# A hybrid attention layer on eight cores: attention joined to the block of the keys, latent heads beside the last threshold searches, w_up one chunk ahead

**Trace summary.** How to read it: one execution, slowest core, us unless ns; L and a number is a source line. 1 busy time by engine, 2 the same in 40 slices (tenths; PEclk the granted TensorE clock), 3 DMA queues, 4 the chain that set the end, 5 groups by cost and what they waited for, 6 DMA issues and landing times. The chain is left out here.

```text
span 2949.0 us, 44850 instructions; the slowest of 8 cores (2909.6 to 2949.0 us)
## 1 busy us (share of the span) xinstructions
PE 2495.6 (85%) x14640; PEld 1186.7 (40%) x14640; DVE 1296.5 (44%) x2565; ACT 1196.6 (41%) x1702; POOL 940.5 (32%) x1246
## 2 busy tenths in 40 slices
PE   1798989899999997009998889769999999999996
PEld 0343434343333332006765644334444444444442
DVE  4454356667585675942348832351122112112214
ACT  1212446576566665007778810332222222222223
POOL 2221323222200000010016612254455445545555
PEclk8887999999999998559999999989999999999998
DMA  9875577566544441046222189304633653464332
GB/s 192 170 143 142 140 167 179 151 165 166 125 97 90 84 97 40 2 119 203 87 88 98 77 196 209 53 19 69 98 59 58 84 88 58 63 94 73 58 58 114
DMA packets 180912, 314.85 MB, mean 107 GB/s; under 512 B 55760, under 2 KB 138064, under 8 KB 168784
## 3 DMA queue, kind: packets, MB, share of 16 engines
q0 software_dynamic: 65136, 141.63, 30.8%
q1 hardware_dynamic: 115552, 170.35, 18.3%
HBM read 396.30 MB, written 57.28 MB: 154 GB/s over the span
## 5 line engine op out<-in xcount | busy, mean ns | idle before, releaser
L2313 PE MATMUL bkT<-hmT,wu 128*128 128x512 bf16 x2048 | 446.0, 380 | 2.0 <-DVE hmT L2130 2.0
L1249 DVE TENSOR_SCALAR_CACHE_REDUCE junkI<-score,bis 128x512 uint8<-128x512 f32 (+7 forms) x144 | 376.1, 2612 | 28.6 <-POOL score L1141 12.7
L1955 POOL TENSOR_TENSOR x<-et,x 128x512 f32<-128x512 f32 x256 | 335.2, 1310 | 166.8 <-ACT et L137 166.8
L1353 PE MATMUL pmC<-wkd,xT 128*128 128x512 bf16 x1536 | 376.1, 389 | 3.9 <-ACT ki_tok L261 3.9
L1211 ACT ACTIVATE relu<-pz 128x1024 bf16<-128x1024 f32 x288 | 294.6, 1023 | 164.0 <-PE pz L1451 160.7
L1578 ACT ACTIVATE PT<-pS 128x1024 bf16<-128x1024 f32 (+3 forms) x352 | 295.5, 868 | 74.4 <-PE pS L1659 43.1
L2327 PE MATMUL bkF<-wd,aT 128*128 128x512 bf16 x1224 | 285.4, 382 | 23.7 <-POOL aT L1949 20.7
L2313 PEld LDWEIGHTS bkT<-hmT,wu 128*128 128x128 bf16 x2048 | 200.6, 98 | 244.7 <-issue 4.1
L2164 DVE TENSOR_TENSOR x<-bkF,x 128x512 f32<-128x512 f32 x153 | 105.7, 691 | 423.0 <-PE bkF L2327 423.0
L2030 ACT ACTIVATE rt<-bkT 128x512 f32<-128x512 f32 x128 | 76.4, 597 | 378.8 <-PE bkT L2313 378.8
L1949 POOL TENSOR_TENSOR aT<-rt 128x512 bf16<-128x512 f32 x128 | 132.9, 1038 | 280.8 <-ACT rt L2030 280.8
(11 more groups left out here) (250 smaller groups left out, 3238.5 us busy)
## 6 DMA issues: line engine op xcount, KB each, us to landing
xT<-xT POOLq DMA_DIRECT2D x64, 512.0 KB, 7.0
wu<-w_up POOLq DMA_DIRECT2D x16, 2048.0 KB, 21.9
wd<-w_down POOLq DMA_DIRECT2D x16, 2048.0 KB, 30.3
xk<-x_all SPq DMA_DIRECT2D x28, 1024.0 KB, 6.5
Vm_scr<-Vm_st SPq DMA_DIRECT2D x8, 1032.0 KB, 6.7
V<-Vm_scr SPq DMA_DIRECT2D x8, 1032.0 KB, 7.5
V<-Vd_scr SPq DMA_DIRECT2D x8, 1032.0 KB, 7.4
xh<-xq SPq DMA_DIRECT2D x16, 512.0 KB, 32.6
```

What stands on the lines that cost most here:

```text
L1249: dve.tensor_scalar(out=junk_t[:, 0:n], in0=sc[:, 0:n], scalar1=bs[:, 3:4], scalar2=0.0, op0=ALU.is_ge, op1=ALU.add, accum_out=bs[:, 4:5]) ...
L1353: i = pe.matmul(pc_r[m % 3][:, 0:n], lhsT=x[:, c, :], rhs=w[:, c, :], start=c == 0, stop=c == 15)
L1955: pool.tensor_tensor(out=xs, in0=et_r[e % 2][:], in1=xs, op=ALU.add).then_inc(p_dx, 1)
L2313: i = pe.matmul(pu_r[k % 3][:], lhsT=wu[:, c, fb * 128:(fb + 1) * 128], rhs=hmT[:, c, half * 512:(half + 1) * 512], start=c == 0, stop=c = ...
```

**Timings so far.**

| | us |
|---|---|
| median of 3 runs (2933.14 to 2954.56) | 2938.28 |
| the profiled execution | 2950.56 |
| its span, core 6, the slowest | 2949.0 |
| spans of the other cores | 2909.6 to 2938.6 |
| PE busy | 2495.6 (85%) |
| DVE busy | 1296.5 (44%) |
| ACT busy | 1196.6 (41%) |
| POOL busy | 940.5 (32%) |
| mean granted TensorE clock, core 6 | 0.931 |

**Computes.**

```python
h = rmsnorm(x, g_mix)
c_q, c_kv, k_rope, q_d, k_d, v_d, q_idx, k_idx, w_idx = split(h @ w_in)
a = mla_mixer(...)   # 8 heads: low-rank q (512) and kv (256), 128 nope + 64 shared rope dims,
                     # softmax over all keys whose 64-chunk is not later than the query's
bb = dsa_mixer(...)  # 8 heads of 128: score = sum_h w[h] * relu(q_idx[h].k_idx) over 16 index heads,
                     # the 256 best admissible keys of each query, softmax over these alone
x = x + concat([a, bb]) @ w_out
x = x + cross_attention(rmsnorm(x), rmsnorm(mem))      # 4 heads, 256 memory tokens
x = x + square(relu(rmsnorm(x) @ w_up)) @ w_down       # 2048 -> 8192 -> 2048
y = rmsnorm(x)
```

**Patch.**

1. The attention block is gone: its engine lists are appended to the key stage's ticks. Unit e of attention stands in tick TA + e, with TA = NS + 2 = 386, behind what the key stage has for that tick. `stage_end` and the waits for all stores between the two go; single waits take their place.
2. Attention's buffers lie where the key stage frees space; its score banks are pz and a pair made of psc and pmKV, its output banks the three pmC, its transposes use ptrK.
3. The planner's rates: 1.0 and 1.9 in the value stretch (0.85 and 1.15), and 1.0 for `dve` behind it (1.5). No batch is planned in units 5 to 8 of a head. All units and sums now stand before tick 362; slots 4, 5, 6 and 7 are searched in ticks 194 to 229, 243 to 284, 299 to 345 and 363 to 441, so the last ten passes of slot 7 stand beside heads 0 to 2. The first batches of slots 4, 5 and 6 stand in ticks 227, 282 and 343, those of slot 7 in 439, 440, 443 and 444.
4. All latent masks are multiplied by POOL. DVE, not POOL, clears QrP's halves, in tick NS - 6.
5. Loads: KT0, QnT and kropeT from tick 218, V0 in 372, QrP in 378, head 1 in 386; QdT and the mask (in two parts) in front of head 6's place in SP's list.
6. MLP: w_up, Relus and squares of chunk ch + 1 stand ahead of w_down and the adds of chunk ch.

The diff, cut to its core:

```diff
             elif T < NS:
-                rate, dve = 0.85, 1.15
+                rate, dve = 1.0, 1.9
             else:
-                rate, dve = 1.0, 1.5
+                rate, dve = 1.0, 1.0
...
-            if m < len(BATCHES) and BATCHES[m][0] < len(part_at) and T >= part_at[BATCHES[m][0]] + 2:
+            if m < len(BATCHES) and BATCHES[m][0] < len(part_at) and T >= part_at[BATCHES[m][0]] + 2 and not (T >= TA and 5 <= (T - TA) % NU_A <= 8):
...
+        p1 = ps(st, "pscKV", [128, 2, 512], F32)
+        psc, pkv = p1[:, 0, :], p1[:, 1, :]
+        pS_r = [pz, p1]
+        pO_r = [p[:, 0:387].rearrange("p (s d) -> p s d", s=3) for p in pc_r]
...
+        def by_pool(e):
+            return e // NU_A < 8 or e % NU_A in POOL_UNITS
...
+                for T in range(NALL):
+                    if T == NS1 + 26:
...
+                        k_load(0)
+                        sp.dma_start(out=QnT[:], in_=QnT_scr).then_inc(ld_q, 16)
+                        sp.wait_ge(pe_tr, turn_no["d", NQ - 1, 3] + 1)
+                        sp.dma_start(out=kropeT[:], in_=krT_scr).then_inc(ld_q, 16)
+                    if T == NS - 12:
...
+                        sp.dma_start(out=V_r[0][:], in_=Vm_scr[0]).then_inc(ld_kt[0], 16)
+                    if T == NS - 6:
+                        sp.wait_ge(pe_mm, 96 + lo_end)
+                        for r in range(2):
+                            sp.dma_start(out=QrP[64 * r:64 * r + 64, r, :, :], in_=QrT_scr[64 * r:64 * r + 64]).then_inc(ld_q, 16)
+                    if T == TA:
+                        sp.wait_ge(pe_mm, 96 + len(seq2))
+                        kv_load(1)
+                    hh, gi = (T - TA) // NU_A + 1, (T - TA) % NU_A
+                    if 2 <= hh < 16 and gi == 1:
+                        kv_load(hh)
...
+                def latent_mask(e):
...
+                    pool.wait_ge(a_exp, e + 1)
+                    pool.tensor_tensor(out=t, in0=t, in1=m, op=ALU.mult).then_inc(p_pm, 1)
...
+                    if T == NS - 6:
+                        dve.wait_ge(pe_mm, 96 + lo_end)
+                        for r in range(2):
+                            dve.memset(QrP[64 - 64 * r:128 - 64 * r, r, :, :], 0.0).then_inc(v_qr, 1)
...
+                        if hh == 0:
+                            pe.wait_ge(ld_q, 64)
+                            pe.wait_ge(v_qr, 2)
...
+                    e = T - TA
+                    if e == 0:
+                        for n in range(LOOK):
+                            qk(n)
+                    if e >= 0:
+                        if e + LOOK < NE:
+                            qk(e + LOOK)
+                        pv(e)
+                        if e >= NU_A and e % NU_A == 4:
+                            turn(e // NU_A - 1)
...
+                squares(0)
                 for ch in range(NCH):
-                    if 1 <= ch and ch + 1 < NCH:
-                        load_u(ch + 1)
+                    if ch + 2 < NCH:
+                        load_u(ch + 2)
+                    if 1 <= ch and ch + 1 < NCH:
                         load_d(ch + 1)
+                    if ch + 1 < NCH:
+                        squares(ch + 1)
...
+                relus(0)
+                for ch in range(NCH):
+                    if ch + 1 < NCH:
+                        relus(ch + 1)
...
+                up(0)
+                for ch in range(NCH):
+
+                    if ch + 1 < NCH:
+                        up(ch + 1)
+                    wd, aT = wd_r[ch % 2], aT_r[ch % 2]
                     pe.wait_ge(p_aT, 8 * (ch + 1))
```

More of the change, by code:

```diff
@@ L800, in build_program @@
     NS = NS1 + 3 * len(seq2)
+    TA = NS + 2
+    NALL = TA + NE
     hi_at = {t: n for n, (hi, t) in enumerate(seq2) if hi}
+    lo_end = 1 + max(n for n, (hi, t) in enumerate(seq2) if not hi)
     KB0 = [s * (s + 1) // 2 for s in range(NQ + 1)]
@@ L884, in build_program @@
     end_at = [sum_at[2 * KB0[s + 1] - 1] for s in range(NQ)]
+    assert sum_at[-1] < TA and NTICK < TA + 6 * NU_A
     turn_no = {}
-    for T in range(NTICK):
+    for T in range(NALL + 1):
         g, i = T // 24, T % 24
@@ new lines, in pv @@
+                def pv(e):
+                    hh, gi = e // NU_A, e % NU_A
+                    V = V_r[hh % 2]
+                    P = PT_r[e % 8][:].rearrange("p a n -> p (a n)")
+                    if e == 0:
+                        pe.wait_ge(a_vd, len(seq2))
+                    if by_pool(e):
+                        pe.wait_ge(p_pm, pmask[e])
+                    else:
+                        pe.wait_ge(v_pm, vmask[e])
+                    for kt, s0, c0 in UNITS[gi]:
+                        for s in range(s0, NQ):
+                            if kt == 0 and hh and s in (0, 3, 6):
+                                pe.wait_ge(v_o, 3 * (hh - 1) + s // 3 + 1)
+                            c = c0 + 128 * (s - s0)
+                            i = pe.matmul(pO_r[s // 3][:, s % 3, :], lhsT=P[:, c:c + 128], rhs=V[:, kt, :],
+                                          start=kt == 0 and s in (0, 3, 6), stop=kt == 4 * s + 3 and s in (2, 5, 7))
+                    i.then_inc(pe_pv, 1)
@@ L1452, in _ @@
                         x.then_inc(pe_z, 1)
[L1455 to L1462, removed]
@@ L1476, in build_program @@
[L1476 to L1494, removed]
@@ L1937, in _, with squares @@
                 load_u(1)
-                for ch in range(NCH):
-                    if 1 <= ch and ch + 1 < NCH:
-                        load_u(ch + 1)
-                        load_d(ch + 1)
+                def squares(ch):
                     for fb in range(4):
@@ L2023, in _, with relus @@
                 act.wait_ge(v_hm, 2 * NQ)
-                for ch in range(NCH):
+                def relus(ch):
                     for k8 in range(8):
```

399 lines of the change are left out of this document (195 added, 204 removed).

**Outcome.** The edit saved 4.4% of the run time.

The changed kernel takes 2815.7 us (median of 2812.8, 2815.7 and 2821.3) against 2938.3 for the kernel before it: a ratio of 0.956, 95% interval 0.953 to 0.960 (these two medians alone give 0.958). The forecast was 2815 from a median of 2938, a gain of 123 us; the medians measured lie 122.6 us apart.

What follows compares the result with a forecast made beforehand. TensorE, busy 85% of the span, idles around the last threshold search and the stage border, and in the MLP for POOL's squares. Attention's 86 us and the MLP's 37 off the median 2938 give 2815 us, range 2780 to 2858.

Steps and rivals of the forecast that it cites:

- The last search starts where it did: Value stretch: TensorE waits 12, 14 and 17 us for DVE's masks; last search starts at 1183, before at 1180.57.
- QrP's zeros: Start of attention: DVE clears each half in 2.1 us, ending at 1229; TensorE waits 19 us before its first attention matmul.
- Heads 0 and 1: First latent heads beside the last search: TensorE waits 5 and 3 us for DVE's outputs; latent heads end at 1447.
- Latent masks on POOL at nothing: Latent heads: 13 us of POOL's masks a head, each with 2.5 us of cover, cost nothing; ends 0 and 79 us.
- The sparse heads at nothing: Sparse heads after the latent ones: they keep their instructions, so no change in time.
- The MLP: w_down's waits for POOL's last square in 16 chunks all go: gain 36.6 us, ends 30 and 37.
- The sum: Whole kernel: gains of 86 and 37 us, 123 off the median of 2938, give 2815 us.
- the second: Rival: DVE's lateness costs more, with outputs or batches meeting TensorE again in heads 1 to 3; 25 us, 2840; chance 0.15.
- the third: Rival: a DVE search pass holds POOL, so latent masks come late; 24 us, 2839; chance 0.05.
- the fifth: Rival: slower than before, as each of 176 latent units waits for POOL's mask; at 0.9 us each 2973; chance 0.02.
- the fourth: Rival: the MLP's order gives nothing, as another wait takes the place of the squares; 2852; chance 0.03.
- The first, that DVE's lateness costs less: Rival: in the search, no clock loss and stores in time give 17 us back, 2798; chance 0.15.

Runs made afterwards that it cites:

- e3: The changed kernel with the planner's search rate in the value stretch at 1.6 instead of 1.9: 2769.4 us, ratio 0.942.
- e12: The changed kernel with QrP's zeros, still on DVE, written as half as many 4-byte elements: 2810.7 us, ratio 0.957.
- e9: The changed kernel with POOL multiplying unit 5's mask ten times and unit 12's five times in each latent head: 2833.8 us.
- e1: The changed kernel with the MLP's old order put back, attention as changed: 2857.5 us, ratio 0.971.
- e11: The kernel before with the MLP's new order alone: 2896.5 us, ratio 0.982.

**Why the forecast held, step by step.**

- **The last search starts where it did: right in place, by errors that cancel and for a reason that goes less deep than I took it.** Forecast 370.2 us behind the start of the value stretch, measured 364.9 (801.91 to 1166.79). The first mask wait was 5.3 us, not 12: TensorE was at tick 227 at 79.2 us, not 73, as K and V of the last group are still expanded in the first ticks (17 matmuls, 5.6 us). The other two were 11.8 and 13.0 for 14 and 17. "All of the faster plan goes into waits" was true of this plan only. It was a loss in the change and not a bound: e3 started the last search 40 us earlier, by one number.
- **QrP's zeros: mis-sized.** I took 2.1 us for each half from the pace of the fold and had 3.5 from POOL's own row as the other end; it was 3.47, and 0.91 ahead of each: 8.8 for 4.2. The fold's row was the wrong neighbour: e12 shows that a memset goes by elements, 0.85 ns each in both forms. Attention started 50.1 us behind the last reduce, not 46; TensorE waited 25.4, not 19.
- **Heads 0 and 1:** 7.3 and 3.1 for 5 and 3. From the first attention matmul to head 7's end 219.1 us (1216.93 to 1436.01), forecast 218.
- **Latent masks on POOL at nothing: right**, with 3.8 us of cover (e9; 2.5 was the estimate), 428 ns in and out of the search. The Trainium skill (SBUF — State Buffer, "Who interferes with whom") has the ports locked against POOL by DVE in a 2-port mode or with two SBUF inputs, and a pass has one input; the trace agrees, 428 ns each. The threshold mask, for which the prediction allowed 1.3 us, held a pair of masks by half a microsecond.
- **The sparse heads at nothing: wrong.** "Sparse heads, projections and cross attention keep their instructions" is so, but not their order: transposes two units and a copy one unit earlier cost 7 us on core 4, of the 11.9 in that stretch. Of the other 4.9, 1.2 stand between the last head and the first projection; the rest is scattered up to w_up and was not taken apart.
- **The MLP: right in the mechanism, too small.** 36.6 us of waits and 6.6 of half clock behind them (busy time of w_down's two groups), 40.0 in e1 and 45.2 in e11. The clock was priced in the value stretch and left out here: my range for the MLP ended at 37.
- **The sum: right, with luck in it.** It is -118.8 on the mean of the cores and -122.6 in the medians, forecast -123. On core 4, 11.9 us stood in no term and the stretch to the first sparse mask gave 6.2 less than forecast, while the last search came 3.5 better and the MLP 6.4; mask waits of 30.1 for 43 us hid the larger wait for the zeros. That the medians meet the forecast to 1 us is these errors cancelling.

Of the rivals, the second's waits for batches in heads 2 and 3 did not show, the third and the fifth are excluded by the 428 ns and by e9, and the fourth by e11. The first, that DVE's lateness costs less, was half so: the mask waits were 13 us shorter than forecast, but half clock did follow them (0.61 over 6.5 us), and the gain was lost elsewhere. A time below its 2798 took a better plan (e3).

**What to carry to other kernels.**

When two engines' queues are interleaved by a written plan, add up the waits of each for the other over the same stretch. If both are large, the plan's pace is wrong, and one number in it may be worth more than a moved instruction: here 30 us of mask waits and 36 of score waits went together. A wait is worth removing only as far as the next queue behind it has room (25 us of wait gave 7.5, then 10 gave 10), so set the pace first. And where instructions only change place, price the place.

**What the hardware showed.**

- A wait costs more than its length: behind 11.77 us of idling the clock was 0.61 on average for 6.5 us; behind 2.29 us it was 0.50 (1.2 of 2.4 GHz) in one place and 1.00 in another. Sixteen waits of 2.29 us cost 6.6 us of busy time beside their 36.6.
- Ten multiplications of one mask by POOL, each waiting for the one before, took 5.5 us where the instructions alone are 4.3; TensorE stood only for what went beyond 3.8.
- DVE writes zeros of bf16 (64 x 4096) no faster than POOL, 3.47 and 3.5 us, and in 4-byte elements in half the time, 1.76.
- Cores of one execution reach slot 0's first reduce up to 32 us apart (329.5 to 361.5 before, 327.9 to 348.6 after), under instructions that no kernel here changed. The slowest core's time moves with that, so small gains are read on the mean of the cores.
